# The SSD state product as three fp32r matmuls, with the second eight steps moved

## The diff under test

The state product becomes three fp32r matmuls. ScalarE writes b_hi beside its copy of B and C*B, and in a new stage rounds xdt_decayed to xcd_hi; VectorE takes both remainders in a new stage decayed_lo, ahead of decayed_cb in the same slot, over the places of their sources. The last chunk of each group has none of this and no xdt_decayed. The second eight steps begin one unit sooner and are 2 units apart. neg_acs goes, and chunk_decay takes its place.

```diff
@@ -111,8 +111,8 @@
 SSD_STAGES = (
     ("PE", "x_and_bc", 1), ("PE", "products", 4), ("ACT", "load_decay", -7),
     ("ACT", "load_start_decay", 4), ("ACT", "bc_out", 1), ("ACT", "start_decay", 5),
-    ("ACT", "squares", 7), ("ACT", "clamp_0", -3), ("ACT", "clamp_1", -2), ("ACT", "decay", -1), ("DVE", "x_dt", 2),
-    ("DVE", "decayed_cb", 3), ("DVE", "new_state", 5), ("DVE", "gated_y", 5), ("POOL", "mask_cb", 0),
+    ("ACT", "squares", 7), ("ACT", "decayed_hi", 2), ("ACT", "clamp_0", -3), ("ACT", "clamp_1", -2), ("ACT", "decay", -1), ("DVE", "x_dt", 2),
+    ("DVE", "decayed_lo", 3), ("DVE", "decayed_cb", 3), ("DVE", "new_state", 5), ("DVE", "gated_y", 5), ("POOL", "mask_cb", 0),
     ("POOL", "x_skip_term", 1), ("POOL", "sum_tiles", 1))
 RIDES = {}
 
@@ -126,7 +126,7 @@
 
     if n < N_SSD // 2:
         return 2 * AT[("ga", 0)] + 2.125 * n
-    return 2 * AT[("xs", 6)] - 1 + 1.875 * (n - N_SSD // 2)
+    return 2 * AT[("xs", 6)] - 2 + 2 * (n - N_SSD // 2)
 
 
 ATT_AT = (-4.5, -3.25, -2, -0.5, 1, 2.75, 4.5, 6.25, 8, 9.75, 11.5, 13, 14.25, 15.5, 16.75, 18)
@@ -223,6 +223,10 @@
         st = sb("state", [P, SEQ], 178)
         yo = sb("y_off", [P, SEQ], 180)
         bncb = sb("b_nat_cb", [P, 2 * P], 182)
+        b_hi = sb("b_nat_hi", [P, P], 183.5, F32R)
+        b_lo = sb("b_nat_lo", [P, P], 182, F32R)
+        xcd_hi = sb("xdt_decayed_hi", [P, SEQ], 193.5, F32R)
+        xcd_lo_of = [sb(f"xdt_decayed_lo{i}", [P, SEQ], o, F32R) for i, o in enumerate((142, 174))]
         sq2 = sb("y_sq_sums", [P, NT, P], 203.5)
         sq1 = sb("y_sq_pair", [P, 2 * P], 205.5)
 
...
@@ -662,7 +666,14 @@
                         if n:
                             eng.wait_ge(d_m, n)
                             eng.wait_ge(d_mm, n)
+                            eng.wait_ge(d_bl, (NT - 1) * (n // NT) + min(n % NT, NT - 1))
+                        if n % NT < NT - 1:
+                            A.activation(b_hi[:, :], PS[:, 3, 0:P], ACT.Copy)
                         A.activation(bncb[:, :], PS[:, 3, 0:2 * P], ACT.Copy).then_inc(d_bcs, 1)
+                    elif what == "decayed_hi":
+                        if n % NT < NT - 1:
+                            eng.wait_ge(d_xcd, (NT - 1) * (n // NT) + n % NT + 1)
+                            A.activation(xcd_hi[:, :], xcd_of[n // 8][:, :], ACT.Copy).then_inc(d_xh, 1)
                     elif what == "start_decay":
                         eng.wait_ge(d_e2, 32 * (n + 1))
                         A.activation(e2[:, :, :], e2[:, :, :], ACT.Exp).then_inc(d_e2x, 1)
...
@@ -975,12 +985,20 @@
                                         bcast(dt[:, cc, hs], HG, HD), ALU.mult).then_inc(d_xc, 1)
                         if n == 0:
                             eng.wait_ge(d_ddt, 1)
-                        V.tensor_tensor(xcd[:, :].rearrange("p (h q) -> p h q", h=HG), xv,
-                                        bcast(ddt[:, cc, hs], HG, HD), ALU.mult).then_inc(d_xcd, 1)
+                        if cc < NT - 1:
+                            V.tensor_tensor(xcd[:, :].rearrange("p (h q) -> p h q", h=HG), xv,
+                                            bcast(ddt[:, cc, hs], HG, HD), ALU.mult).then_inc(d_xcd, 1)
                     elif what == "decayed_cb":
                         eng.wait_ge(d_cbm, n + 1)
                         eng.wait_ge(d_exp, n + 1)
                         V.tensor_tensor(ag, ag, bncb[:, P:2 * P].unsqueeze(1).broadcast_to([P, HG, P]), ALU.mult).then_inc(d_m, 1)
+                    elif what == "decayed_lo":
+                        if cc < NT - 1:
+                            eng.wait_ge(d_bcs, n + 1)
+                            V.tensor_tensor(b_lo[:, :], bncb[:, 0:P], f32(b_hi[:, :]), ALU.subtract).then_inc(d_bl, 1)
+                            eng.wait_ge(d_xh, (NT - 1) * g + cc + 1)
+                            V.tensor_tensor(xcd_lo_of[n // 8][:, :], xcd[:, :], f32(xcd_hi[:, :]),
+                                            ALU.subtract).then_inc(d_xl, 1)
                     elif what == "new_state":
                         eng.wait_ge(d_mm, n + 1)
                         sv = st[:, :].rearrange("p (h q) -> p h q", h=HG)
...
@@ -1334,7 +1352,7 @@
                         ins.then_inc(a_pv, 1)
                     if what == "x_and_bc":
                         eng.wait_ge(c_out, 8 + 4 * (g + 1))
-                        take(2, d_xcd, n + 1)
+                        take(2, *((d_xcd, (NT - 1) * g + cc + 1) if cc < NT - 1 else (d_xc, n + 1)))
                         for t in range(TG):
                             ins = T.transpose(PS[:, 2, t * P:(t + 1) * P], xs[:, TG * g + t, tok], ident[:, :])
                         ins.then_inc(d_x, 1)
@@ -1343,12 +1361,13 @@
                         T.matmul(PS[:, 3, P:2 * P], bc[:, g, tok], bc[:, NG + g, tok], start=True,
                                  stop=True).then_inc(d_bc, 1)
                     if what == "products":
-                        ag, xc, xcd = ag_of[n // 8], xc_of[n // 8], xcd_of[n // 8]
+                        ag, xc = ag_of[n // 8], xc_of[n // 8]
                         if cc < NT - 1:
-                            eng.wait_ge(d_xcd, n + 1)
-                            eng.wait_ge(d_bcs, n + 1)
+                            eng.wait_ge(d_bl, (NT - 1) * g + cc + 1)
+                            eng.wait_ge(d_xl, (NT - 1) * g + cc + 1)
                             take(6, d_stp, (NT - 1) * g + cc + 1)
-                            T.matmul(PS[:, 6, :], bncb[:, 0:P], xcd[:, :], start=True, stop=True)
+                            three(PS[:, 6, :], (b_hi[:, :], b_lo[:, :]),
+                                  (xcd_hi[:, :], xcd_lo_of[n // 8][:, :]), True, True)
                         if cc:
                             eng.wait_ge(d_stp, (NT - 1) * g + cc)
                             take(4, d_yd, n + 1)
```

More of the change, by code:

```diff
@@ L252, in hybrid_layer @@
         dt = sb("dt", [P, NT, NH], 199)
-        nacs = sb("neg_acs", [P, NT, NH], 199.5)
-        cdec = sb("chunk_decay", [P, NT, NH], 193.5)
+        cdec = sb("chunk_decay", [P, NT, NH], 199.5)
         dsk = sb("d_cols", [P, 16], 200.25)
@@ L345, in hybrid_layer @@
              "x_skip", "st_scaled", "diag", "yoff", "yadd", "yskip", "y", "sq", "sq1", "sq2", "sum", "state")]
+        d_xh, d_bl, d_xl = sem("ssd_xcd_hi"), sem("ssd_b_lo"), sem("ssd_xcd_lo")
         g_bc = sem("gnorm_broadcast")
@@ L911, in rides @@
                         eng.wait_ge(acs_tp, 1)
-                        V.tensor_scalar(nacs[:, :, :].rearrange("p t h -> p (t h)"), PS[:, 3, 0:NT * NH],
-                                        -1.0, None, ALU.mult).then_inc(acs_nat, 1)
                         V.tensor_copy(acs, PS[:, 3, 0:NT * NH]).then_inc(acs_nat, 1)
@@ L916, in rides @@
                                       PS[:, 3, NT * NH:2 * NT * NH]).then_inc(acs_nat, 1)
-                        eng.wait_ge(acs_nat, 3)
-                        V.tensor_tensor(ddt, cdec[:, :, :], nacs[:, :, :], ALU.add).then_inc(d_dd, 1)
+                        eng.wait_ge(acs_nat, 2)
+                        V.tensor_tensor(ddt, cdec[:, :, :], acs.rearrange("p (t h) -> p t h", t=NT),
+                                        ALU.subtract).then_inc(d_dd, 1)
                     elif what == "end_decays":
@@ L1285, in rides @@
                         eng.wait_ge(acs_ev, 1)
-                        take(3, acs_nat, 3)
+                        take(3, acs_nat, 2)
                         for t in range(NT):
```

## The computation

```
xc = xs * dt                                   # per head
a_cs = cumsum(dt * A, axis=chunk)
y_diag = einsum('bclsgj,bcsgjp->bclgjp', cb * decay, xc)
decay_states = exp(a_cs[:, :, -1:] - a_cs)
states = einsum('bclgn,bclgjp->bcgjpn', bc, xc * decay_states)
h_new = h * chunk_decay + states               # scan over the chunks
y_off = einsum('bclgn,bcgjpn->bclgjp', cc, h_before_chunk) * exp(a_cs)
y = y_diag + y_off + xs * d_skip
```

## The kernel as it stood

| engine | busy us | share of the span | share of the chain that ended last |
|---|---|---|---|
| TensorE | 1019.6 | 99% | 89% |
| VectorE | 642.0 | 62% | 8% |
| ScalarE | 457.5 | 44% | 2% |
| GpSimd | 69.4 | 7% | - |

### One profiled run, no edit

How to read it: one execution, slowest core, us unless ns; L and a number is a source line. 1 busy time by engine, 2 the same in 40 slices (tenths; PEclk the granted TensorE clock), 3 DMA queues, 4 the chain that set the end, 5 groups by cost and what they waited for, 6 DMA issues and landing times.

```text
span 1028.8 us, 13393 instructions
## 1 busy us (share of the span) xinstructions
PE 1019.6 (99%) x5095; PEld 832.2 (81%) x5095; DVE 642.0 (62%) x909; ACT 457.5 (44%) x818; POOL 69.4 (7%) x112
## 2 busy tenths in 40 slices
PE   9999999999999999999999999999999999999997
PEld 8887777777788888888888888898888888888886
DVE  7636999794476685985754544666666676641323
ACT  6344555454555545765533222544444444331233
POOL 0000000000231120122220100000000000000000
PEclk9999999999999999999999999999999999999999
DMA  7622221225556424445362743223232223332322
GB/s 219 123 85 82 83 62 63 83 83 120 159 133 162 133 72 137 140 127 153 100 205 82 266 143 108 77 82 113 91 122 82 82 85 119 93 128 87 95 69 82
DMA packets 123498, 116.48 MB, mean 113 GB/s; under 512 B 21342, under 2 KB 111782, under 8 KB 123447
## 3 DMA queue, kind: packets, MB, share of 16 engines
q1 hardware_dynamic: 95509, 94.74, 29.9%
q10 hardware_dynamic: 25346, 12.59, 5.2%
q0 software_dynamic: 2592, 8.46, 2.2%
HBM read 109.41 MB, written 6.36 MB: 113 GB/s over the span
## 4 chain that ended last, share of the span: by engine, by line
PE 89%; DVE 8%; ACT 2%; issue 1%; DMA 0%; SPq 0%; ACTq 0%; DVEq 0%
PE banks L1259 27%; PE banks L1260 27%; PE banks L1261 27%; DVE conv_acc L1207 3%; PE banks L1363 1%; DVE w_lo L856 1%; PE banks L1356 1%; PE banks L1331 1%; PE banks L1351 1%; PE banks L1339 1%; DMA w_raw<-in_w_in 0%; ACT probs L614 0%; PE banks L1321 0%; PE banks L1311 0%; ACT w_hi L576 0%
## 5 line engine op out<-in xcount | busy, mean ns | idle before, releaser
L856 DVE TENSOR_TENSOR w_lo<-w_raw,w_hi 128x1024 fp32r<-128x1024 f32 (+1 forms) x166 | 198.3, 1234 | 123.7 <-ACT w_hi L576 122.4
L576 ACT ACTIVATE w_hi<-w_raw 128x1024 fp32r<-128x1024 f32 (+1 forms) x166 | 164.1, 1037 | 109.2 <-PE banks L1261 107.9
L1259 PE MATMUL banks<-xn_hi,w_hi 128*128 128x512 f32 x528 | 211.5, 401 | 0.0
L1260 PE MATMUL banks<-xn_lo,w_hi 128*128 128x512 f32 x528 | 206.1, 390 | 0.0
L1261 PE MATMUL banks<-xn_hi,w_lo 128*128 128x512 f32 x528 | 206.0, 390 | 0.0
L1259 PE MATMUL banks<-hn_hi,w_hi 128*128 128x512 f32 (+1 forms) x376 | 141.3, 376 | 0.0
L1260 PE MATMUL banks<-hn_lo,w_hi 128*128 128x512 f32 (+1 forms) x376 | 141.2, 375 | 0.0
L1261 PE MATMUL banks<-hn_hi,w_lo 128*128 128x512 f32 (+1 forms) x376 | 141.2, 375 | 0.0
L1259 PEld LDWEIGHTS banks<-xn_hi,w_hi 128*128 128x128 f32 x528 | 99.1, 188 | 28.2 <-issue 8.5
L1261 PEld LDWEIGHTS banks<-xn_hi,w_lo 128*128 128x128 f32 x528 | 99.1, 188 | 21.4
L1260 PEld LDWEIGHTS banks<-xn_lo,w_hi 128*128 128x128 f32 x528 | 99.3, 188 | 19.0
(11 more groups left out here) (221 smaller groups left out, 1429.8 us busy)
## 6 DMA issues: line engine op xcount, KB each, us to landing
w_raw<-in_w_in SPq DMA_DIRECT2D x29, 1024.0 KB, 5.4
w_raw<-in_w_up SPq DMA_DIRECT2D x22, 1024.0 KB, 5.0
decay<-acs_scratch ACTq DMA_DIRECT2D x16, 512.0 KB, 5.9
w_raw<-in_w_ssd_o SPq DMA_DIRECT2D x8, 1024.0 KB, 5.3
w_raw<-in_w_down SPq DMA_DIRECT2D x8, 1024.0 KB, 5.0
w_raw<-in_w_in SPq DMA_DIRECT2D x16, 256.0 KB, 4.5
w_raw<-in_w_attn_o SPq DMA_DIRECT2D x16, 256.0 KB, 4.7
decay_off<-acs_scratch ACTq DMA_DIRECT2D x32, 128.0 KB, 3.6
```

The source lines that it names most:

```text
L576: A.activation(whi[:, c % 2, lo_:hi_], raw[:, c % 2, lo_:hi_], ACT.Copy).then_inc(w_rounded, 1)
L856: V.tensor_tensor(wlo[:, c % 2, lo_:hi_], raw[:, c % 2, lo_:hi_], f32(whi[:, c % 2, lo_:hi_]), ALU.subtract).then_inc(w_split, 1)
L1259: T.matmul(out_, w[0], m[0], start=first, stop=False)
L1260: T.matmul(out_, w[0], m[1], start=False, stop=False)
```

## A guess before measuring

The prediction took TensorE to bound the kernel in the sixteen SSD steps. From 1030.7 us it took off 3.2 for shorter products and added 0.5 for late operands: 1028.0 us, between 1026.0 and 1031.4.

## On the chip

New time over old: 1.0021, so close to no change.

The changed kernel takes 1032.56 us (median, 1032.04 to 1033.99) against 1030.62 us before: ratio 1.0021, 95% interval [1.0015, 1.0027]. It is 1.9 us slower. The profiled execution took 1032.32 us, its span is 1030.6 us.

What follows compares the result with a forecast made beforehand.

Steps and rivals of the forecast that it cites:

- TensorE gains by the shorter product: State product on TensorE: 0.95 us falls to about 0.69, about 0.27 us saved each, about 3.2 us over twelve.
- two passes: Old state product on TensorE: one float32 matmul in two passes, taking 0.95 us.
- TensorE sets the pace in the stretch of the steps: Sixteen SSD steps: TensorE busy 99%, 89% of the last-ending chain, so a shorter state product shortens the kernel.
- a late operand would cost 0.5 to 1 us at the products on xs chunks: Two second-half steps on xs chunks: convolution and weight remainder come between on VectorE, costing TensorE 0.5 to 1 us.
- VectorE's 1.0 us of remainders: Ahead of the decay product on VectorE: remainders of 0.77 and about 0.2 us, leaving 0.4 us before the diagonal products.
- the wider spacing would ease the load: Second eight steps: spread from 1.875 to 2 units, easing their load, but each has the same phase to the chunks.
- The strongest way to the other side: VectorE 1 us late in half the steps: TensorE waits 8 us, gains 3.2, about 1035 us; slower overall had chance 0.18.

## Looking back

### Why the prediction was wrong

The prediction was 1028.0 us, faster by 0.3%; the kernel came out at 1032.56 us, 0.2% slower.

**The main cause.** Near 440 us the kernel does not wait for TensorE but for VectorE and ScalarE, which go through their work in a fixed order, and the change put work into that order ahead of a bank that TensorE needs. Here the units of 24 matmuls write two banks (buffers for TensorE's results) in turn, so the convolution that empties unit 64's bank (bias on ScalarE, then three operations on VectorE) must end before unit 66 can start. Before the change it ended 3.4 us ahead of unit 66. After it TensorE stops there for 2.7 us, and then runs 1.7 us longer because its granted clock has fallen to 0.51. Two things make the convolution late. One is the move: step 9's new_state and gated_y now lie between the convolutions of units 63 and 64, and from the start of the first to the end of the second it is 13.45 us, for 10.35 before. The steps moved alone, with the old product, made the kernel 1.2 us slower, with a stop of 1.5 us and no slow clock. The other is the new operands: step 9's rounding on ScalarE, which waits for VectorE's xdt_decayed, and its remainders on VectorE delay the convolution of unit 63 by 1.5 us each, side by side (3.82 us from step 9's x-times-dt operation to that convolution, for 2.33 without them). With step 9's rounding and remainders both left out the stop was 1.7 us, the clock stayed full, and the kernel took 1030.74 us, 1.8 us less than with them; with the remainders alone left out it took 1032.57 us, as much as the whole change.

**That TensorE gains by the shorter product** was right, the size a little high. The prediction took 0.95 us of the one step that it showed for 0.69 us, 0.27 us a product and 3.2 us in all. Measured over the twelve, from the start of each to the start of what follows: 10.94 us before, 8.74 after, 0.18 us a product and 2.2 us in all. The 0.95 us ran to the start of the diagonal products, and some 0.09 us of it stays there whatever product stands ahead: the same step takes 0.77 us with three fp32r matmuls, and of the eight products with another follower seven took 0.85 or 0.86 us before, and seven 0.68 or 0.69 after. TensorE's part alone, without remainders, without ScalarE's rounding of xdt_decayed and without the move, took 1028.42 us against 1030.45: the 2.0 us come through when the operands cost next to nothing.

The prediction called the old product two passes, as the profile counts two instructions. The Trainium skill, on the page "FP8 and Floating Point Precision", section "TensorE Precision Notes", says that a true float32 product takes four passes through the array. This trace agrees in time, roughly: four times the 0.23 us between fp32r matmuls is an estimate of 0.92 us, and the twelve took 10.94 / 12 = 0.91 us on average, 0.85 to 1.04 each. The sum went by the time, so the wrong name cost it nothing.

**That TensorE sets the pace in the stretch of the steps** is the step that failed first. It was read from a busy share of 99% and hardly any wait. That is true of the whole stretch, and says nothing of the slack behind it: between 411 and 463 us VectorE was already busy in 8 to 9 tenths, and a wait on a product of 0.3 us was the sign that there an operand came just in time. The chain that ended last in the trace before shows it outright. TensorE's 89% of it is an average: for 35 us at the start of the second eight steps the chain runs on VectorE and ScalarE, and it comes back to TensorE by that very wait, at step 10's state product:

```profile
411.11 0.25 PE banks L1261
411.38 0.61 ACT conv_tanh L783
...
445.69 0.61 DVE xdt_decayed L978
446.34 1.12 PE banks L1351 x2
```

Work added to VectorE or ScalarE along this piece delays TensorE, and what TensorE saves inside it comes back as a longer wait: with TensorE's part of the change alone, the two products inside it were some 0.36 us shorter, and step 10's product lost 1.02 us where it had lost 0.49. In the trace after, the chain again leaves TensorE, from 405 us up to 441.66.

**That a late operand would cost 0.5 to 1 us at the products on xs chunks** (0.5 us in the sum) looked at the wrong consumer. The late operand itself cost 0.64 us, at step 9's product. What cost 2.7 us, and 1.7 more by the clock, was the work behind the operand in the same queue: a convolution that frees a bank. The prediction also counted only VectorE's 1.0 us of remainders, and not that ScalarE, working in order, stands still until xdt_decayed is there (18.5 us in all) and holds back what stands behind its rounding.

**That the wider spacing would ease the load** was half right. With the new products in the old places the kernel took 1039.24 us, 9.0 us above the kernel before, with waits of 1.9, 2.5 and 3.1 us at three products; with the move it is 1.9 us above. But it has a price that the prediction left out: with the steps moved and nothing else the kernel took 1031.44 us against 1030.23, with a stop of 1.5 us at the same place. The move trades the three waits for one smaller stop. The strongest way to the other side that the prediction named, remainders 1 us late in half of the steps and 1035 us, had the right sign and the wrong shape: one place, not eight.

**The slow clock** was in no term of the sum. It is 1.7 of the 4.4 us that the stop cost.

### What to carry to other kernels

A rounding and a remainder on side engines are not free because the main engine is busy 99% of the time: follow each engine's own order behind the new operation up to the next thing that frees a buffer for the main engine, look for the wait of a few tenths that shows where the slack is used up, and read the chain that ended last stretch by stretch and not by its shares of the whole. When two engines prepare operands in parallel, taking the work from one of them shows nothing if the other is as late, so both have to be taken out before the delay is called unimportant. In such a stretch moved work can come back as another stop: with step 9's new_state and gated_y put behind the convolution, the stop before unit 66 went and one of 4.7 us at the next product took its place.

### What the hardware showed that was not expected

TensorE's granted clock stayed at 1.00 behind the stops of 1.5 us (the steps moved alone) and 1.7 us (step 9 without rounding and remainders), and was 0.51 in the 3.4 us behind the stop of 2.7 us. With the stop of 3.4 us (step 9 without remainders) it was 0.53, and the matmuls behind it were at 0.43 us too, and with the products in the old places the granted clock was 0.58 to 0.66 in the 3.7 to 4.6 us behind the waits of 1.9 to 3.1 us. The Trainium skill, "TensorE: Matmul & The Clock Gate", section "What's actually happening", describes two clock levels of 1.2 and 2.4 GHz, the lower one after idleness; the granted clock and the spacing of 0.43 for 0.23 us agree.

The weight remainder that lies in the late chain took 2.90 us for its two halves, for 2.35 us before, while GpSimd's two small sums beside it took 0.99 and 1.32 us (timeline after the change), for 0.74 and 0.47 before:

```profile
436.49 2.90 DVE L867 TENSOR_TENSOR w_lo<-w_raw,w_hi 128x1024 fp32r<-128x1024 f32 x2
...
437.31 0.99 POOL L562 TENSOR_TENSOR y_sq_pair<-y_off 128x256 f32<-128x256 f32 x1 [15.20 <-ACT y_off L683]
438.38 1.32 POOL L567 TENSOR_TENSOR y_sq_sums<-y_sq_pair 128x128 f32<-128x128 f32 x1
```

The Trainium skill, "SBUF — State Buffer", section "Who interferes with whom", says that a VectorE instruction with two inputs in SBUF contends with a GpSimd instruction that reads SBUF. The durations agree with that: in the steps moved alone the two met as well and the remainder took 2.90 us, and with step 9's new_state and gated_y behind the convolution, where the sums came only at 443.52 us, it took 2.36 us at 434.09. It would be 0.5 us of the stop, but no run took the sums away and left the rest as it was, so this share is argued and not shown.
